# Loading the paged cache in another order: keys of all batches ahead, values behind them in pairs

## The edit

The values of batches 0 to 3 are no longer loaded in turn with their keys at step sgla_out. They are loaded behind the keys of the second four: values 0 and 1 behind keys 5, values 2 and 3 behind keys 7. Waits, buffers and the number of loads are as they were.

```diff
                         for b in range(4):
                             load_pages(layer, b, "cache_k", k_pages, k_ready)
-                            load_pages(layer, b, "cache_v", v_pages, v_ready)
                     if kind == "kcT" and step[1] < 4:
                         b = step[1]
                         e.wait_ge(ready(("kcT", b)), filled(("kcT", b)))
                         load_pages(layer, b + 4, "cache_k", k_pages, k_ready)
+                        if b % 2:
+                            for b2 in (b - 1, b):
+                                load_pages(layer, b2, "cache_v", v_pages, v_ready)
                     if kind == "spv" and step[1] < 2:
```

## What the kernel has to compute

```python
k_sel = jnp.where(is_past, cache_k[layer, page, off], take(k_new, nidx))
v_sel = jnp.where(is_past, cache_v[layer, page, off], take(v_new, nidx))
...
logits = jnp.einsum('bqhgd,bqkhd->bqhgk', qg, k_sel.astype(jnp.float32)) * HEAD_DIM ** -0.5
logits = jnp.where(valid[:, :, None, None, :], logits, -jnp.inf)
p = jax.nn.softmax(logits, axis=-1)
o = jnp.einsum('bqhgk,bqkhd->bqhgd', p, v_sel.astype(jnp.float32))
```

## Baseline

| what | value |
|---|---|
| profiled execution: time, span | 1833.26 us, 1831.5 us |
| TensorE (PE) busy | 1747.9 us (95%) |
| VectorE, ScalarE, GpSimd busy | 60%, 43%, 43% |
| the chain that ended last: PE, SyncE's queue, DMA | 73%, 3%, 2% of the span |
| mean granted clock of TensorE | 0.988 |
| k_pages and v_pages loads | 32 each, 128 KB, 2.1 us from issue to landing |
| PE idle until k_pages landed (L1785) | 5.7 us in 3 waits, both layers |
| first product with values (L1830), layer 0 | starts at 317.58 us |

### Its profile

The page is one execution under the profiler, slowest core; times in us unless marked ns, Lnnn a source line. Parts: engine busy times, 40 slices in busy tenths (PEclk is TensorE's granted clock), DMA queues, the critical chain, the costliest instruction groups (busy, mean ns, idle before and its releaser), DMA issues.

```text
span 1831.5 us, 33285 instructions
## 1 busy us (share of the span) xinstructions
PE 1747.9 (95%) x12738; PEld 1638.1 (89%) x12738; DVE 1099.6 (60%) x2146; ACT 796.6 (43%) x1535; POOL 784.0 (43%) x510
## 2 busy tenths in 40 slices
PE   7998998999999999999999999999999999999998
PEld 6886897788999999999987778877899999999998
DVE  3856775365587537637647658645556874474463
ACT  4442214465566426426434332236645662363352
POOL 2323442342446447536333333515234564574452
PEclk9999999999999999999999999999999999999999
DMA  4232224214223423313222222341143234233122
GB/s 154 68 85 70 59 66 134 70 36 115 82 81 93 116 59 99 111 50 87 59 76 73 62 72 73 79 127 50 54 111 103 59 93 116 70 93 104 51 64 78
DMA packets 263303, 151.06 MB, mean 82 GB/s; under 512 B 15910, under 2 KB 255594, under 8 KB 263146
## 3 DMA queue, kind: packets, MB, share of 16 engines
q1 hardware_dynamic: 263146, 148.94, 29.5%
HBM read 141.53 MB, written 7.37 MB: 81 GB/s over the span
## 4 chain that ended last, share of the span: by engine, by line
PE 73%; DVE 14%; ACT 4%; issue 3%; SPq 3%; DMA 2%; POOL 1%; DVEq 0%; ACTq 0%; POOLq 0%
PE prod L1456 32%; PE prod L1510 8%; PE prod L1511 8%; PE prod L1512 8%; PE prod L1400 2%; PE prod L1401 2%; PE prod L1402 2%; PE aux L1867 1%; PE aux L1855 1%; SPq L1244 1%; DVE scores L2801 1%; DVE in_lo L2362 1%; SPq L1250 1%; DVE top L2799 1%; PE aux L1628 1%
## 5 line engine op out<-in xcount | busy, mean ns | idle before, releaser
L1891 POOL TENSOR_TENSOR w_lo<-w_raw,w_hi 128x1024 fp32r<-128x1024 f32 (+2 forms) x160 | 370.1, 2313 | 752.7 <-ACT w_hi L1992 748.2
L1992 ACT ACTIVATE w_hi<-w_raw 128x1024 fp32r<-128x1024 f32 (+2 forms) x160 | 163.2, 1020 | 276.4 <-PE prod L1456 244.9
L1456 PE MATMUL prod<-in_hi,w_hi 128*128 128x288 f32 x1024 | 238.8, 315 | 8.8 <-DVE in_lo L2362 7.8
L1456 PE MATMUL prod<-in_lo,w_hi 128*128 128x288 f32 x1024 | 224.4, 302 | 0.0
L1456 PE MATMUL prod<-in_hi,w_lo 128*128 128x288 f32 x1024 | 224.1, 301 | 0.0
L1510 PE MATMUL prod<-t_hi,ff_hi 128*128 128x288 f32 x704 | 208.6, 296 | 1.2 <-ACT in_sum L2046 0.6
L1456 PE MATMUL prod<-mid_hi,w_hi 128*128 128x288 f32 x960 | 207.6, 298 | 2.1 <-DVE mid_lo L2362 2.1
L1511 PE MATMUL prod<-t_lo,ff_hi 128*128 128x288 f32 x704 | 207.9, 295 | 0.0
L1512 PE MATMUL prod<-t_hi,ff_lo 128*128 128x288 f32 x704 | 207.1, 294 | 0.0
L1456 PE MATMUL prod<-mid_lo,w_hi 128*128 128x288 f32 x960 | 206.3, 296 | 0.0
L1456 PE MATMUL prod<-mid_hi,w_lo 128*128 128x288 f32 x960 | 206.3, 296 | 0.0
(11 more groups left out here) (332 smaller groups left out, 3695.7 us busy)
## 6 DMA issues: line engine op xcount, KB each, us to landing
w_raw<-in_w_in SPq DMA_DIRECT2D x72, 512.0 KB, 3.9
ff_gate<-in_w_ffn_gu SPq DMA_DIRECT2D x44, 512.0 KB, 5.2
ff_up<-in_w_ffn_gu SPq DMA_DIRECT2D x44, 512.0 KB, 4.0
w_raw<-in_w_ffn_down SPq DMA_DIRECT2D x32, 512.0 KB, 3.8
w_raw<-in_w_o SPq DMA_DIRECT2D x16, 512.0 KB, 3.9
w_raw<-in_w_ffn_down SPq DMA_DIRECT2D x16, 384.0 KB, 3.3
k_pages<-in_cache_k SPq DMA_DIRECT2D x32, 128.0 KB, 2.1
v_pages<-in_cache_v SPq DMA_DIRECT2D x32, 128.0 KB, 2.1
```

The costliest lines, as they stand in the source:

```text
L1456: ins = e.matmul(slot(g)[:, h, :], w[:, slot_w, i * P:(i + 1) * P], a[:, i, h * HALF:(h + 1) * HALF], start=first, stop=last)
L1891: e.tensor_tensor(w_lo[:, p % 2, 0:n], w_raw[:, p % RAW_RING, 0:n], w_hi[:, p % 2, 0:n].bitcast(F32), ALU.subtract).then_inc(w_lo_done, 1)
L1992: e.activation(w_hi[:, p % 2, 0:n], w_raw[:, p % RAW_RING, 0:n], ACT.Copy).then_inc(w_hi_done, 1)
```

## On the chip

Change in run time: -0.54%.

The changed kernel took 1821.44 us (median of 6 runs, 1819.51 to 1822.41), the kernel before 1831.55 us (median of 6, 1826.42 to 1832.05). The ratio is 0.9946, with a 95% interval of 0.9934 to 0.9958: 10.1 us by the medians, 7.7 to 12.1 us by the interval. The prediction was 1823 us.

The account below looks back on a forecast made before the run. The prediction took the kernel as bound by TensorE (95% busy), held up here by loads of cached pages; removing 5.7 us of waits and 2 x 1.8 us of slow work saves 9.3 us, giving 1823 us, range 1818 to 1830.

Parts of the forecast that it names:

- Keys of batch 4 leave at about 298.5 us and land, with those of batch 5, by 305, ahead of their use: Layer 0, SyncE's queue: eight loads end at about 295, weight panel at about 297.5, then these keys; use at about 308.
- Idle time and the slow stretch behind it, 5.7 + 2 x 1.8 = 9.3 us: Both layers: TensorE's 5.7 us of waits for keys and 1.8 us a layer at lower clock should go, 9.3 us.
- In layer 1 the wait is the same, with 3.11 us of it on the chain: Layer 1: TensorE waits for keys as in layer 0, 3.11 us on the chain; both layers' waits come to 5.7 us.
- All of it lies on the path: Both layers: the whole 9.3 us shortens the kernel, as TensorE's products follow directly.
- wait for softmax: Behind the gain: part of it may return as this wait or in prompt attention; no size given.
- The values keep about 3 us in hand: Values of batches 0 and 1 land at about 309.5 us, their product comes at about 312.5 us: 3 us in hand.
- the strongest way to the other side: SyncE held, values late: 5 us wait and lower clock each layer, about 1839 us; slower by over 0.3%: 0.06.

## Review

### Why the prediction was right

The main cause of the measured outcome: in the kernel before, SyncE issued eight value loads ahead of the keys of batch 4, and TensorE stood idle until those keys landed, 3.18 us in layer 0 and 2.48 us in layer 1, and then worked at half clock for a while. With the change both are gone, and the stretch from the transposes of batch 0 to the first product with values went from 19.83 to 14.81 us and from 19.11 to 14.81 us, 9.3 us of the 10.1 us by which the medians differ.

- *Keys of batch 4 leave at about 298.5 us and land, with those of batch 5, by 305, ahead of their use.* They left from 297.86 to 301.55 us, and TensorE did not wait for them. The time came out near for another reason than the one given, which was luck: the panel of weights ahead of them was to hold SyncE until about 297.5, but SyncE had issued it by 294.2 us and then waited for the transposes of batch 0, which free the buffer. After the change it is this buffer, and no longer the order, that sets when the keys of batch 4 leave. A kernel with the order of the first sixteen loads changed, but with all sixteen still ahead of the keys of batch 4, took 1830.77 us, as before (ratio 0.9997); one that put off only four of the value loads took 1822.24 us (0.9953), nearly as with the change. So it is the number of loads ahead of these keys that matters, and four fewer are enough. With only two fewer, TensorE still waited, 1.29 us in layer 0.
- *Idle time and the slow stretch behind it, 5.7 + 2 x 1.8 = 9.3 us.* The stretches gave 9.32 us. Of the 1.8 us a layer, 1.5 were put on 18 products and 0.3 on the transposes. The products did take 1.4 and 1.5 us longer before, at a granted clock of 0.50 for the most part. The 0.3 us are only in part the clock: in a kernel that put off one batch's values only, a wait of 1.29 us was left in layer 0, the clock stayed at 1.00, the eight transposes still took 0.29 us longer, and the stretch took 16.46 us, 1.65 us above that of the change. The loss in the products belongs to the longer waits of the kernel before.
- *In layer 1 the wait is the same, with 3.11 us of it on the chain.* This was misread: 3.11 us is the load from its issue to its landing, and TensorE was at work for part of that time. It waited 1.38 and 1.10 us there, 2.48 us in all. The sum was not touched by it, as its 5.7 us are 3.18 + 2.48.
- *All of it lies on the path.* The share of DMA and SyncE's queue in the chain fell from 5% to 0%, and from the first product with values of layer 0 to the first key load of layer 1 it took 868.5 us before and 868.4 us after. No wait for softmax took anything back.
- *The values keep about 3 us in hand.* The last value load of batches 0 and 1 left by 306.2 us and takes 2.1 us, and the product came at 311.33 us: 3 us in hand. That the values would come too late, the strongest way to the other side, did not come about, but it was a real danger: with these values four loads later, TensorE waited 1.81 and 2.24 us for them, and the kernel took 1830.38 us, ratio 0.9998 to the kernel before. The 1839 us forecast for that case rest on a wait of 5 us a layer, which no run made, and do not follow from the other terms either: two layers of 5 + 1.8 us on top of 1822.4 us (the 1831.7 us before less 9.3) give 1836 us.

One quantity came out larger than thought, though the prediction's sum did not need it: in the kernel with the late values, waits of 1.81 and 2.24 us drew 3 us of loss beyond the wait in each layer, and not the 1.8 us of the kernel before, because the level stayed low for some 6.8 us in place of 3.4.

### What to carry to other kernels

Where one queue issues all loads in order, look in the trace for the load that was issued long after its buffer came free, and count what stands ahead of it that is needed later: here eight loads of 1.1 us each, where four fewer sufficed. Order loads by when they are used, and check the margin on the other side too, since putting the values off four loads further than the change did cost all that was won. Price a wait of TensorE with what comes behind it, read from the same products at either level of the clock. Here a wait of 1.3 us cost 0.4 us beyond itself, with the clock at 1.00 throughout. The waits of the kernel before, 3.2 and 2.5 us, cost 1.8 us a layer beyond themselves, and waits of 1.8 and 2.2 us for late values cost 3 us.

### What was not expected of the hardware

The loss behind a wait does not simply grow with the wait. After 3.18 us of idle time ahead of the transposes of batch 4, the stretch lost 1.8 us beyond the wait. With the values late, TensorE waited only 1.81 us for them, and the stretch lost 3.0 us beyond that (28.66 - 23.86 - 1.81), as TensorE had the lower level for some 6.8 us of full work, against 3.4 us. Layer 1 shows the same: 1.8 us lost behind 2.48 us of waiting, 2.9 us behind 2.24 us. What differs is the work that follows. Behind the keys come the products of the weight panels (x18), while behind the values come shorter and narrower products of the sample attention (the 64-column ones of L1832 and L1805). Whether that is what held the clock down, or only the moment at which the wait fell, was not tried and stays open.
